# A hybrid S5 and retention decoder step on eight cores: output projection in unsplit fp32 tiles, with the mixer's work reordered

### Which function is being tuned?

```python
    h = modulate(rmsnorm(x, norm_mix), sh2, sc2)
    u, q, k, v, g = jnp.split(h @ w_in_mix, IN_SPLITS, axis=-1)
    y_s5, h_re, h_im = s5_scan(u, ...)
    y_s5 = jax.nn.gelu(y_s5)
    glu_a, glu_b = jnp.split(y_s5 @ s5_w_glu, 2, axis=-1)
    s5_out = glu_a * jax.nn.sigmoid(glu_b)
    qh = rotary(q, pos)
    kh = rotary(k, pos) * (RET_DK ** -0.5)
    ret, s_new = retention_chunked(qh, kh, vh, s0)
    ret_out = jax.nn.silu(g) * head_norm(ret)
    x = x + g2 * (jnp.concatenate([s5_out, ret_out], axis=-1) @ w_out_mix)
    h = modulate(rmsnorm(x, norm_ffn2), sh3, sc3)
    x = x + 0.5 * g3 * swiglu(h, ffn2_w_in, ffn2_w_out)
```

### What does the change do?

The output projection takes unsplit fp32 weights in 64-column blocks, as the GLU does, and its weights are stored in another order. Its S5 half and its retention half are summed in different PSUM banks and added to the residual one after the other; the reading and transposing of rows is gone there, and so are the splits of its weights and activations. Own g is computed behind own q and ahead of v, the GLU ahead of S. VectorE turns the last two S5 input tiles ahead of the low part of v's first chunk. GpSimd rotates k in place of VectorE. The buffers of the chunks behind g are chosen anew, and six dummy matmuls follow the mean of squares.

```diff
--- before.py
+++ after.py
@@ -45,6 +45,8 @@
 DOWN2 = UP2 + FT
...
+GROUPS = (((0, 4), (4, 6), (6, 8)), ((0, 4), (4, 8)))
+
...
 
-        mid_places = (2, 0, 1, 2, 0, 1, 8, 9, 2, 0) + (1, 8) + (9, 3, 4, 5)
-        late_places = (7, 1, 8, 2, 0, 9, 3, 4, 5, 6)
+        mid_places = (2, 0, 1, 2, 0, 1, 8, 9, 2, 0) + (1, 2) + (0, 8, 9, 3)
+        late_places = (4, 5, 6, 7, 1, 2, 0, 8, 9, 3)
...
@@ -383,12 +388,8 @@
                 same = [b for b in range(c) if place(b) == place(c)]
                 if same:
                     sp.wait_ge(*used(same[-1]))
-                elif place(c) == 7:
-                    sp.wait_ge(y_done, 1)
-                elif place(c) >= 8:
-                    sp.wait_ge(m_done, CT)
-                elif place(c) == 6:
-                    sp.wait_ge(late_done, UP2 - GLU)
+                elif place(c) >= 7:
+                    sp.wait_ge(*{7: (y_done, 1), 8: (m_done, CT), 9: (m_done, CT)}[place(c)])
...
-            for c in range(RAW, OUT + 1):
+            for c in range(RAW, CHUNKS):
+                if c == UP2 + 4:
+                    sp.wait_ge(ssm_ready, 1)
+                    sp.dma_start(a["ssm"], ssm_out[:].rearrange("p r t w -> p (r t w)")).then_inc(stored, 16)
+                if c == UP2 + 12:
+                    sp.wait_ge(snew_ready, 1)
+                    sp.dma_start(a["ret"], s_new[:].rearrange("p w n -> p (w n)")).then_inc(stored, 16)
...
-            sp.wait_ge(ssm_ready, 1)
-            sp.dma_start(a["ssm"], ssm_out[:].rearrange("p r t w -> p (r t w)")).then_inc(stored, 16)
-            for c in range(OUT + 1, CHUNKS):
-                if c == UP2 + 6:
-                    sp.wait_ge(snew_ready, 1)
-                    sp.dma_start(a["ret"], s_new[:].rearrange("p w n -> p (w n)")).then_inc(stored, 16)
-                load_chunk(c)
...
                 lo_half(t, 1)
+
+            def rotate_k(t):
+
+                pool.wait_ge(kt_ready, t + 1)
+                if t == 0:
+                    pool.wait_ge(m_read, CT)
...
+                            for n in ("rk_cos", "rk_sin"))
+                st.mark(tt(kr_tmp[:, 0], k[:, :, 0], cos, ALU.mult))
+                st.mark(tt(kr_tmp[:, 1], k[:, :, 1], sin, ALU.mult))
+                st.mark(tt(kr_tmp[:, 2], k[:, :, 0], sin, ALU.mult))
+                st.step(tt(kr_tmp[:, 3], k[:, :, 1], cos, ALU.mult))
+                st.mark(tt(k[:, :, 0], kr_tmp[:, 0], kr_tmp[:, 1], ALU.subtract))
+                st.step(tt(k[:, :, 1], kr_tmp[:, 2], kr_tmp[:, 3], ALU.add))
+            for t in range(4):
+                rotate_k(t)
+            pool.sem_inc(rope_done, 1)
...
             read_rotary(q_o, swp, own_b)
 
+
+            act.wait_ge(own_ready, 2)
+            act.wait_ge(scanned, 1)
+            fn(g_o[:], own4(pn0), ACT.Silu).then_inc(g_ready, 1)
+
             act.wait_ge(tok_ready, 4)
-            act.wait_ge(scanned, 1)
             for t in range(4):
                 copy(vt[:, t], tok[t]).then_inc(v_ready, 1)
 
-            def split_out(i):
-
-                act.wait_ge(*arrived(OUT + i))
-                act.wait_ge(*((m_read, CT), (half_done, 3), (tok_ready, 4), (nf_ready, 1))[i])
-                copy(whi_out[i][:], buffer(OUT + i)[:]).then_inc(out_hi, 1)
             act.wait_ge(y_ready, 1)
             fn(y_o[:], y_o[:], ACT.Gelu_apprx_tanh).then_inc(gelu_ready, 1)
...
-            split_out(2)
-            split_out(3)
-            act.wait_ge(own_ready, 2)
-            fn(g_o[:], own4(tok[1]), ACT.Silu).then_inc(g_ready, 1)
 
             def split_late(n):
 
                 if n >= CHUNKS - UP2:
                     return
                 act.wait_ge(*arrived(UP2 + n))
-                if n == 3:
-                    act.wait_ge(snew_done, 1)
-                else:
-                    act.wait_ge(late_done, (UP2 + n - 4 if n >= 4 else OUT + n) + 1 - GLU)
...
+                act.wait_ge(*((rope_done, 1), (half_done, 3), (tok_ready, 4), (snew_done, 1))[n] if n < 4 else (late_done, UP2 + n - 4 + 1 - GLU))
                 copy(whi_late[n % 4][:], buffer(UP2 + n)[:]).then_inc(hi2_ready, 1)
-            for n in range(2):
+            for n in range(3):
...
-                        fn(rms[:, 0:1], eps_t[:], ACT.Sqrt)
+                        have_root_table()
 
             def own_root(j):
-                for b in range(2):
-                    act.wait_ge(xo_sum_ready, 2 * j + b + 1)
-                    t = slice(4 * b, 4 * b + 4)
-                    fn(nt_o[:, t], xo[:, t], ACT.Square).then_inc(xo_sq_ready, 1)
+                for n, (lo, hi) in enumerate(GROUPS[j]):
+                    act.wait_ge(xo_sum_ready, len(GROUPS[0]) * j + n + 1)
+                    fn(nt_o[:, lo:hi], xo[:, lo:hi], ACT.Square).then_inc(xo_sq_ready, 1)
...
-            read_rows(0, UP2)
+            have_root_table()
             own_root(0)
-            split_late(2)
             split_late(3)
...
                 st.mark(stt(out=v_in[:, :, w], in0=h_in[:], scalar=cstv("flag")[:, w:w + 1], in1=h0[:, w], op0=ALU.mult, op1=ALU.add))
             st.wait()
             c_mul(v_in, v_in, enter[:, 0], enter[:, 1], c8)
-            split_lo(PV)
             turn_inputs(2)
             turn_inputs(3)
+            split_lo(PV)
             at_entry = z[:, :, :, 0:2 * GB:GB]
...
             rotary(k_o, swp_k, 1).then_inc(qd_ready, 1)
-            for t in range(4):
-                rotate_k(t)
-            dve.sem_inc(rope_done, 1)
+            st.step(tt(y_o[:], u_o[:], prmv("skip").unsqueeze(2).broadcast_to([P, CT, OS]), ALU.mult))
+            dve.wait_ge(y_done, 1)
+            tt(y_o[:], y_o[:], own4(pn1), ALU.add).then_inc(y_ready, 1)
             rotary(q_o, swp, 2).then_inc(qd_ready, 1)
             dve.wait_ge(qd_ready, 2)
             dec = cstv("qdec").rearrange("p (w h n) -> p w h n", w=2, h=HEADS)
             for w in range(2):
                 tt(q_dec[w][:], q_o[:], dec[:, w], ALU.mult).then_inc(qd_ready, 1)
 
-            dve.wait_ge(y_done, 1)
-            st.step(tt(y_o[:], u_o[:], prmv("skip").unsqueeze(2).broadcast_to([P, CT, OS]), ALU.mult))
-            tt(y_o[:], y_o[:], own4(pn1), ALU.add).then_inc(y_ready, 1)
-
...
+            parts = ((1, slice(0, GB)), (0, slice(GB, OS)))
+
+            def residual(g, banks, groups, done, last=True):
+                for bank, (lo, hi), ready in zip(banks, groups, done):
+                    dve.wait_ge(*ready)
+                    t = slice(lo, hi)
+                    sums = own4(bank)[:, 0:hi - lo]
+                    for c, cols in parts:
+                        factors = mod[:, g + lo:g + hi, c:c + 1].broadcast_to([P, hi - lo, cols.stop - cols.start])
+                        st.mark(tt(gs[:, t, cols], sums[:, :, cols], factors, ALU.mult))
+                    st.wait()
+                    ins = tt(xo[:, t], xo[:, t], gs[:, t], ALU.add)
+                    if last:
+                        ins.then_inc(xo_sum_ready, 1)
+                    else:
+                        st.step(ins)
...
-            split_out(0)
             dve.wait_ge(s_done, 1)
             dve.wait_ge(s0_in, 16)
             tt(s0[:, 0], s0[:, 0], tok[2], ALU.add).then_inc(s_ready, 1)
             dve.wait_ge(sc_done, 1)
             tt(scm[0:OS], tok[1][0:OS, 0:HEADS * OS].rearrange("p (h n) -> p h n", h=HEADS),
                cstv("smask")[0:OS].rearrange("p (h n) -> p h n", h=HEADS), ALU.mult).then_inc(scm_ready, 1)
-            split_out(1)
+            dve.wait_ge(sig_ready, 1)
+            dve.wait_ge(late_done, 2)
+            tt(mix[:, 0:CT], sig[:], own4(own_b), ALU.mult).then_inc(glu_ready, 1)
+            split_late(0)
...
             ins.then_inc(on_ready, 1)
-            split_out(2)
-
-            dve.wait_ge(sig_ready, 1)
-            dve.wait_ge(late_done, 2)
-
-            def split_mix(t):
-                st.step(v.tensor_copy(mix_hl[:, t, 0], mix[:, t]))
-                return tt(mix_hl[:, t, 1], mix[:, t], mix_hl[:, t, 0].bitcast(F32), ALU.subtract)
-            for t in (slice(0, 2), slice(2, CT)):
-                st.step(tt(mix[:, t], sig[:, t], own4(own_b)[:, t], ALU.mult))
-                split_mix(t).then_inc(glu_ready, 1)
-            split_out(3)
             dve.wait_ge(onturn, 1)
             dve.wait_ge(g_ready, 1)
-            st.step(tt(mix[:, CT:DT], g_o[:], own4(tok[2]), ALU.mult))
-            split_mix(slice(CT, DT)).then_inc(r_ready, 1)
+            tt(mix[:, CT:DT], g_o[:], own4(tok[2]), ALU.mult).then_inc(r_ready, 1)
+
+            residual(G2, (own_a, own_b), ((0, 4), (4, 8)), [(late_done, OUT + b + 1 - GLU) for b in range(2)], last=False)
...
-            residual(0, G2, (own_a, own_b))
+            residual(G2, tok, GROUPS[0], ((late_done, OUT + 3 - GLU), (out_done, 1), (late_done, OUT + 4 - GLU)))
 
             def split_normed(t):
                 st.step(v.tensor_copy(nf_hl[:, t, 0], nf[:, t]))
                 tt(nf_hl[:, t, 1], nf[:, t], nf_hl[:, t, 0].bitcast(F32), ALU.subtract).then_inc(nf2_ready, 1)
```

(174 more changed lines are left out.)

11 lines of the change are left out of this document (2 added, 9 removed).

### What does the profiler show before the change?

One profiled execution on the slowest core, in us unless ns is written; L12 is line 12 of the kernel. 1 busy time (PEld: TensorE's weight loads), 2 busy tenths in 40 slices (PEclk: granted clock), 3 DMA queues, 4 the chain that ended last, 5 costly groups with the idle time before them and its releaser, 6 DMA issues.

```text
span 675.7 us, 9001 instructions; the slowest of 8 cores (666.7 to 675.7 us)
## 1 busy us (share of the span) xinstructions
PE 632.2 (94%) x3450; PEld 492.7 (73%) x3450; DVE 546.5 (81%) x821; ACT 259.2 (38%) x324; POOL 210.8 (31%) x278
## 2 busy tenths in 40 slices
PE   5798999999999999998999799999989697999995
PEld 4566888888888788886888688887767585666663
DVE  0555998999799899999997747557789978999983
ACT  2724234313211131321312443674040435777762
POOL 0000003999999999996000000160000000000000
PEclk9997999999999999999999899999999798999998
DMA  8994574668565657473755223302461959999940
GB/s 231 333 335 146 186 257 178 215 223 268 210 227 211 248 194 282 162 272 128 251 178 203 80 86 105 125 17 110 168 239 62 319 204 346 291 331 343 346 159 19
DMA packets 20922, 140.05 MB, mean 207 GB/s; under 512 B 2448, under 2 KB 2704, under 8 KB 5904
## 3 DMA queue, kind: packets, MB, share of 16 engines
q1 hardware_dynamic: 20880, 139.49, 59.8%
HBM read 138.58 MB, written 0.90 MB: 206 GB/s over the span
## 4 chain that ended last, share of the span: by engine, by line
PE 45%; DVE 34%; issue 11%; DMA 6%; ACT 3%; SPq 1%; DVEq 0%; ACTq 0%
DVE pn L810 14%; DVE wlo L1004 7%; PE acc L1798 7%; PE acc L1408 6%; PE acc L1588 5%; PE acc L1413 4%; PE acc L1801 3%; DMA x<-in_x 3%; PE pn L1798 3%; PE acc L1427 2%; DMA raw<-in_down 2%; PE pn L1588 2%; PE acc L1747 2%; PE acc L1533 2%; DVE hid L1047 2%
## 5 line engine op out<-in xcount | busy, mean ns | idle before, releaser
L810 DVE SCALAR_TENSOR_TENSOR pn<-ada,c_row 128x1024 f32<-128x1024 f32 x144 | 182.7, 1268 | 3.3
L1408 PE MATMUL acc<-hl,whi 128*128 128x512 f32 x608 | 149.3, 398 | 1.4 <-ACT whi L515 1.4
L1408 PEld LDWEIGHTS acc<-hl,whi 128*128 128x128 f32 x608 | 115.0, 189 | 29.9 <-ACT whi L515 1.9
L515 ACT ACTIVATE whi<-raw 128x2048 fp32r<-128x2048 f32 (+2 forms) x45 | 75.4, 1677 | 56.4 <-DMA raw<-in_down 37.3
L1004 DVE TENSOR_TENSOR wlo<-raw,whi 128x2048 fp32r<-128x2048 f32 (+2 forms) x40 | 81.4, 2034 | 9.2 <-ACT whi L515 8.5
L1413 PE MATMUL acc<-hl,wlo 128*128 128x512 f32 x320 | 82.6, 401 | 1.8 <-DVE wlo L1004 1.8
L515 ACT ACTIVATE hid<-h 128x512 fp32r<-128x512 f32 x22 | 13.9, 632 | 162.6 <-DVE h L1043 162.6
L1408 PE MATMUL acc<-hid,whi 128*128 128x512 f32 x308 | 74.4, 396 | 0.0
L1413 PEld LDWEIGHTS acc<-hl,wlo 128*128 128x128 f32 x320 | 60.7, 190 | 17.0 <-DVE wlo L1004 2.3
L1408 PEld LDWEIGHTS acc<-hid,whi 128*128 128x128 f32 x308 | 58.0, 188 | 14.2
L496 POOL TENSOR_TENSOR hl<-h,hl 128x256 fp32r<-128x256 f32 (+1 forms) x16 | 12.6, 788 | 126.4 <-ACT hl L515 126.1
(11 more groups left out here) (382 smaller groups left out, 1116.2 us busy)
## 6 DMA issues: line engine op xcount, KB each, us to landing
ada<-in_ada SPq DMA_DIRECT2D x36, 1024.0 KB, 6.0
raw<-in_up SPq DMA_DIRECT2D x29, 1024.0 KB, 8.4
raw<-in_down SPq DMA_DIRECT2D x16, 704.0 KB, 6.8
ada_pe<-in_ada_pe SPq DMA_DIRECT2D x8, 1024.0 KB, 28.3
raw<-in_proj SPq DMA_DIRECT2D x8, 1024.0 KB, 5.2
late<-in_up SPq DMA_DIRECT2D x8, 1024.0 KB, 10.1
more<-in_up SPq DMA_DIRECT2D x4, 1024.0 KB, 8.6
late<-in_down SPq DMA_DIRECT2D x4, 1024.0 KB, 12.4
```

The costliest lines, as they stand in the source:

```text
L515: return fn(out, in_, ACT.Copy, scale=scale)
L810: ins = stt(out=junk, in0=ada[i % 2][:, k], scalar=1.0, in1=c_row[:, c], op0=ALU.mult, op1=ALU.mult, accum_out=mod[:, ADA_DVE[2 * i + k], ...
L1408: mm(bank(n), w_of(high(c), t), rhs[:, t, part], start=(t == 0 and part == 0), stop=False)
```

### How fast was the old version?

| | us |
|---|---|
| median of 3 runs (lowest, highest) | 676.43 (676.08, 676.53) |
| profiled execution, its own time | 677.47 |
| its span on the slowest core | 675.7 |
| TensorE busy | 632.2 (94%) |
| VectorE busy | 546.5 (81%) |
| ScalarE busy | 259.2 (38%) |
| GpSimd busy | 210.8 (31%) |
| load of a 1 MB projection chunk, from issue to landing (median) | 5.2 |
| GpSimd, one 128x256 subtraction (mean) | 0.788 |
| GLU on TensorE, both halves, in the chain from 536.94 us | 4.58 |
| eight high-part matmuls of FFN2, in the chain from 578.17 us | 1.87 |

### Did it help?

The kernel needs nearly the same time, 0.22% less.

| | before | after |
|---|---|---|
| median of 19 runs each, us | 676.06 | 674.70 |
| profiled execution, us | 677.47 | 674.49 |
| span of the slowest core, us | 675.7 | 672.5 |
| TensorE, VectorE, GpSimd busy, us | 632.2, 546.5, 210.8 | 629.3, 538.4, 243.1 |

The ratio of the times is 0.9978, 95% interval 0.9968 to 0.9988: 1.5 us faster, where 7.2 us had been forecast. Each time in this document is a median over all executions of a kernel, while the ratios leave out those in which the cores of one die ran at a lower granted clock (two of six in the run of 670.10 us, whose other four have a median of 669.6).

What follows compares the result with a forecast made beforehand. The prediction took chains, not throughput, to bound the kernel around the change, with FFN2 bound by TensorE. It put the sum of its gains and losses at -7.2 us, giving 669.2 us, between 665.5 and 673.5.

Steps and rivals of the forecast that it cites:

- g ahead of v costs 6.2 us: Ahead of v: g's second chunk, loaded once q frees its slot, takes 5.2 us to land; v ends 6.2 us later.
- The output projection would start 3.1 us earlier: Behind v: output projection starts near 548.5 us against 551.6, as g leaves the late chain; gain 3.1 us.
- The projection gives 3.1 us and its smaller last groups 1: Output projection: 9.2 us plus 0.5 for a transpose, against 12.8; gain 3.1. Smaller last groups: about 1 us more.
- FFN2 starts warm, 2 us, less 1 for a late low part: FFN2's start: earlier warm start may give 2 us; a late low part of its second chunk takes back about 1.
- GpSimd as the threat: k's rotation: GpSimd and VectorE block each other, 2.5 us per operation; S waits past 552, kernel about 684; slower: 0.07.

### Why was the prediction wrong?

The forecast was 669.2 us, between 665.5 and 673.5; the kernel took 674.7 us against 676.1, a ratio of 0.9978. The direction was right and the size was not. The main cause of the small gain: with g's product over the core's own tokens put ahead of v, TensorE waits for own g's second weight chunk, which is loaded only when own q has released its slot, and v ends 8.6 us later (39.65 us behind own q's start against 31.08, mean of the cores); that pays back most of the 9.7 us which the shorter chain behind v wins. With that chunk loaded early and the loads behind v kept as few as they were, and nothing else altered, the kernel took 670.1 us, ratio 0.9898 to the kernel before. The forecast had most of that price in it, 6.2 of the 8.6 us; what it had wrong by most is the second loss, in VectorE's work around the output projection, from which 4.1 us had been expected and nothing came. There VectorE makes the low part of a weight of FFN2 (one of the two fp32r parts that the weight is split in) ahead of the head norm. With that and the new state out of the way as well, the kernel took 665.8 us, ratio 0.9844.

**The sum.** The terms that the forecast names are 3.1, 3.1, 1, and 2 less 1: that is 8.2 us, while 7.2 was written as their sum. The slip is small beside the rest, and in the direction of the measurement. From own q's start to the end 1.3 us came of the 8.2. Of the 6.9 that are missing, 2.0 are in the start of the output projection, 4.05 in the stretch from there to FFN2, 0.3 in FFN2's start and 0.6 at the end, of which the forecast had nothing.

**g ahead of v costs 6.2 us.** The mechanism was right and its size too small: 8.6 us on the mean of the cores. The load was put at the median of its kind, 5.2 us; it took 6.7 us on the mean of the eight cores (5.8 to 7.9). The rest of g behind it then took 5.8 us, where the same matmuls took 4.0 in the kernel before. On the slowest core g's rest started 8.0 us behind own q's end and took 5.4 us. The granted clock goes with it, in the stretches of the wait, of the rest of g, and of v (busy time of TensorE, its weight loads, VectorE, ScalarE and GpSimd, granted clock, DMA share, GB/s):

```profile
493.58:501.54 7.96, 0.77 (x16) 0.64 (x16) 7.86 (x6) 2.27 (x4) 7.80 (x6) 0.74 0.84 312
501.54:506.94 5.40, 5.40 (x113) 5.31 (x113) 5.25 (x3) 1.28 (x1) 5.32 (x3) 0.75 0.04 15
507.00:529.40 22.40, 22.40 (x100) 17.85 (x102) 17.96 (x19) 0.43 (x1) 15.29 (x12) 1.00 0.36 141
```

The GLU's first chunk was issued 0.4 us behind the load, and g's first chunk was still on its way until 2.7 us behind the load's issue. The GLU's chunk can't be what made it longer: the kernel before has it 0.4 us behind too, and there the load took 5.8 us on the mean of the cores, 5.4 on the slowest, where g's first chunk had landed 0.8 us before the issue. So the median was too low for this load before any change, and the other 0.9 us are seen but not isolated by a run. The clock is the larger half of the miss, 1.8 us against 1.5: on the slowest core TensorE had run 0.8 us of work in 8.0, and g's rest ran at 0.75, part of it at the lower of the clock's two levels (1.2 GHz, the upper one is 2.4), while v, with no pause before it, ran at 1.00.

**The output projection would start 3.1 us earlier.** On the mean it started 1.1 us earlier: v's later end took 2.4 more than forecast, and the stretch behind v gave 0.4 more than forecast. In that stretch one thing went better than thought, and one worse. S took 3.78 us, not 5.60. Before, TensorE stood still ahead of S, waiting for k's rotation, and S ran at a granted clock of 0.67; now it stands behind the GLU and runs at 1.0. The rows of the stretch of S, first before (TensorE alone) and then after:

```profile
530.77:536.37 5.60, 5.60 (x35) 0.67 0.93 351
```

```profile
539.48:543.30 3.82, 3.82 (x36) 3.82 (x36) 0.01 (x1) 0.00 (x0) 0.00 (x0) 1.00 1.01 292
```

What went worse is a pause of 1.1 to 1.6 us on cores 1, 2, 5 and 7, behind the 125th of the GLU's 128 matmuls, where the program has no wait. No core had it in the kernel before. The trace has a candidate: 16 KB packets on the DMA queue that the profile names "instruction". On these four cores one of them starts 0.8 to 1.0 us ahead of the 125th matmul, on the four cores without the pause 2.2 to 2.5 us ahead. In the other runs too TensorE steps on later than 0.7 us at this place only where such a packet started less than 1.8 us ahead. That fits a wait for instructions, but no run was made to test it.

**The projection gives 3.1 us and its smaller last groups 1.** This is the step that failed outright: from the first matmul of the output projection to the first of FFN2 it was 18.34 us before and 18.29 after. TensorE's own work there is as short as forecast, four chunks at 2.4 us or less (but for one on four cores, below), but it is not what ends last. The prediction followed TensorE and left VectorE's new order unread. VectorE's program has the low part of FFN2's first chunk ahead of the head norm, so that the statistics wait for a weight split that nothing needs before FFN2. The timeline of the slowest core:

```profile
546.89 2.29 DVE L1266 TENSOR_TENSOR late_lo<-late,whi_c 128x2048 fp32r<-128x2048 f32 x1 [1.31 <-ACT whi_c L534]
546.97 0.38 PE L1705 MATMUL acc<-vt,scm 80*80 80x128 f32 x2
...
549.10 0.88 DVE L1285 BATCH_NORM_STATS2 stat<-acc 80x6 f32<-80x128 f32 x4
...
553.24 0.50 PE L1720 MATMUL acc<-prm,on 80*128 80x80 f32 x4 [1.74 <-DVE on L1296]
```

The retention output is done at 547.35, the statistics start at 549.10, and TensorE waits 1.7 us for the normed heads in the middle of the projection. On four cores the wait costs twice, as the first chunk behind it, at the lower clock for most of its time, takes 3.9 us instead of 2.3. The rows of that chunk on core 0 and on core 5:

```profile
549.90:553.80 3.90, 3.90 (x66) 3.90 (x66) 1.45 (x4) 0.00 (x0) 0.00 (x0) 0.56 1.03 340
```

```profile
553.67:555.93 2.26, 2.26 (x65) 2.26 (x66) 1.44 (x4) 0.44 (x2) 0.00 (x0) 1.00 0.97 324
```

Cores 0, 3, 4 and 6 are those whose stretch is 19.1 us instead of 17.5. All eight had the same wait of 1.7 us, and why only four fell to the lower clock isn't shown. With that one low part moved behind the head norm no core fell there, the stretch was 16.35 us on all eight, and the time 673.4 us (ratio 0.9954).

Another part of the loss is VectorE's new state, 2.75 us ahead of the residual's last part, which started at 560.21 although its first sums were ready near 558.2. Its three small groups then ran one behind the other, so that making them small gained nothing. With the new state on GpSimd, and one low part made in its place, the stretch was 17.8 us on the mean and the time 672.7 us (ratio 0.9956). The shortest stretch of any run is the 16.35, which is 2.0 of the 4.1 us that were forecast; the other 2.1 came back in no run.

**FFN2 starts warm, 2 us, less 1 for a late low part.** The net was 0.7 us, so the term was close, and both halves are visible. Eight matmuls that took 3.67 us at a granted clock of 0.50 now run at 1.0. But four low parts of 2.2 us lie between the norm and FFN2's fifth chunk, where the kernel before had three, and they are what ends last: with one of them made ahead of the norm, the first four chunks took 11.53 us instead of 13.10 on every core.

**GpSimd as the threat.** The path to a slower time was that GpSimd's and VectorE's two-input operations block each other. They do, to a lesser degree: the 24 operations of k's rotation took 33.4 us, 1.4 us each, where the forecast had 19 us and the threat 2.5 us each. The timeline after:

```profile
510.32 1.37 DVE L1218 TENSOR_TENSOR rot<-z,et 128x640 f32<-128x640 f32 x1
...
510.97 1.32 POOL L516 TENSOR_TENSOR kr_tmp<-kt,cst 128x256 f32<-128x256 f32 x1
```

GpSimd's operation takes 0.75 us alone and 1.32 here; VectorE's takes 0.82 us before and up to 1.37 here, so the two alternate, and the twelve operations of z's rotation took 15.5 us on VectorE instead of 9.7. The Trainium skill, page "SBUF — State Buffer", section "Who interferes with whom", has a VectorE instruction with two SBUF inputs contend with a GpSimd instruction that reads SBUF; the trace agrees, with 1.37 us against 0.82. The rotation of k ended at 522.5 us, 17 us ahead of S, so the threat did not come true; it shows only once v ends early, where z's rotation holds the S5 output by up to 1.9 us.

**What was tested of it.** The first trial of an earlier g, which also put all four output chunks behind v's end, gained nothing (675.0 us): FFN2's first chunk then came fifth in the queue and ScalarE waited 1.1 to 3.8 us for it on every core. So the exposed load alone is not the whole limit; the loads that bunch behind v's end are another, as soon as there are more of them. They are not all that limits the changed kernel either, since with the loads as they are and only VectorE's work moved it took 672.7 us. The row of ten microseconds around the projection in the changed kernel reads

```profile
550.00:560.00 10.00, 8.26 (x230) 8.01 (x228) 6.83 (x19) 3.40 (x3) 1.24 (x2) 1.00 1.00 335
```

with the DMA engines busy all the time at 335 GB/s. The Trainium skill, page "HBM Reference", section "Specifications (TRN2)", has two cores share a domain, with about 358 GB/s for each; the 335 measured here are near that.

### What carries over to other kernels?

Work that is moved ahead needs its weights ahead too: read when its buffer is released, and price the load by that same load in the trace and not by the median of its kind (5.8 us in the kernel before and 6.7 after, on the mean of the cores, against 5.2 in the median), with TensorE at a lower clock behind the wait. When a chain on one engine is shortened, read the program order of the engine that hands over in its middle: here a 2.3 us weight split stood ahead of a statistic that the retention half of the projection waited for, and moving that one line was worth 1.3 us of time and 1.9 of the stage. And where the time is that of the slowest of eight cores, compare the stages per core, since the cores started the same stage 5 to 9 us apart, and a mean of 18.3 us was 17.5 on four of them and 19.1 on the others.

### What did the hardware show unexpectedly?

- Loads at a busy point are slow by their place in the queue: a chunk of 1 MB that was fifth behind v's end landed 18 us after its issue, where one of the projections takes 5.2 us in the median.
- The same row of matmuls was cheaper here behind other matmuls than behind a wait: S took 3.78 us behind the GLU and 5.60 behind a wait of 5.8 us, at granted clocks of 1.0 and 0.67.
- One wait of 1.7 us left TensorE at full rate on four cores and at half rate on the other four, where the next chunk took 3.9 us instead of 2.3.
- A stream of small matmuls without a wait in it paused for 1.1 to 1.6 us on those cores where a 16 KB packet of the instruction queue had started 0.8 to 1.0 us before, and ran on where it had started 2.2 us before or earlier.
- ScalarE's table load took the wait on S with it: the sigmoid's table came at 543.33 us, when S was done, though ScalarE had been idle for 10 us, so that its 1.28 us were exposed.
- GpSimd's 128x256 operation took 3.1 to 3.2 us beside VectorE's scan and 1.3 beside its products, 0.75 alone.
